# Encoder block on eight cores: another order in the front, with two loads issued sooner

## What was changed

Six edits. On the SyncE queue the two loads of the positions stand behind the first block of x in place of the fourth. The GpSimd queue starts the loads of the input projection when block 2 of the second tile of x has landed (`xl10`), in place of block 5 (`xl13`). The fourth tile's squares and sums stand in two halves around the first group's query latents, and its logarithm and exponential (`xr(3)`) follow them, ahead of the squares of those latents, which become an entry of their own (`qs`). Before, its second half stood around the first gated pair of tile 2. The fourth tile's `xn` and its modulation `h` are moved forward in the list, `h` in two halves.

```diff
--- before.py
+++ after.py
@@ -182,9 +182,13 @@
         out(("kr", g))
         F.append(("rope", g))
 
+    def qs(g, i):
+        square(("qa", g, i))
+        F.append(("qs", g, i))
+
     def qa(g, i):
-        square(("qa", g, i))
         out(("qa", g, i))
+        qs(g, i)
 
     def qst(g):
         out(("qst", g))
@@ -238,28 +242,32 @@
         kr(b)
         if a == 0:
             xs(3, range(4))
-        out(("qa", a, 0))
-        if a == 0:
+            out(("qa", 0, 0))
             xm(3, range(4))
-        square(("qa", a, 0))
-        qa(a, 1)
+            xs(3, range(4, 8))
+            out(("qa", 0, 1))
+            xm(3, range(4, 8))
+            xr(3)
+            qs(0, 0)
+            qs(0, 1)
+        else:
+            qa(a, 0)
+            qa(a, 1)
         small("kn", a, (0,))
         qst(a)
         small("kn", a, (1,))
         if a == 0:
-            xs(3, range(4, 8))
             pairs(2, (0,))
-            xm(3, range(4, 8))
-            xr(3)
+            do("xn", 3, range(4))
             small("kn", 0, (2, 3))
             small("v", 0, (0, 1))
-            do("xn", 3, range(4))
+            do("xn", 3, range(4, 8))
             small("v", 0, (2, 3))
-            do("xn", 3, range(4, 8))
+            do("h", 3, range(4))
             qa(1, 0)
             qa(1, 1)
             pairs(2, (1,), lambda: qst(1))
-            do("h", 3, range(8))
+            do("h", 3, range(4, 8))
             do("dg", 0, (0, 1))
             small("kn", 1, (0, 1))
             n = 2
@@ -639,7 +647,7 @@
             e.dma_start(out=vecs, in_=vecs_d).then_inc(s["vecs"], 16)
             for c in range(8):
                 e.dma_start(out=xs[0][:, c, :], in_=x_d[c, :, gcol(0)]).then_inc(s["xl%d" % c], 16)
-                if c == 3:
+                if c == 0:
                     e.dma_start(out=ropi[64:128, 0, :], in_=bass.AP(pos_h, 0, [[0, 64], [1, 1024]])).then_inc(s["pos"], 16)
                     e.dma_start(out=pos2[64:128, :], in_=bass.AP(pos_h, 1024, [[0, 64], [1, 1024]])).then_inc(s["pos"], 16)
             e.wait_ge(s["md2"], 16)
@@ -698,7 +706,7 @@
 
             for i in range(4):
                 e.dma_start(out=kTm[:, 4 * i:4 * i + 4, :, :], in_=wada_d[4 * i:4 * i + 4].rearrange("j p k m -> p j k m")).then_inc(s["md%d" % i], 16)
-            e.wait_ge(s["xl13"], 16)
+            e.wait_ge(s["xl10"], 16)
             for i in (1, 5, 2, 6, 3, 7, 4, 8, 0):
                 if i == 0:
                     e.wait_ge(s["xl5"], 32)
@@ -1044,9 +1052,10 @@
                     b = T.bank[label][0]
                     e.activation(out=kT[0:64, 2 * label[2], gcol(g)], in_=bank(b, 0, 64), func=AF.Identity).then_inc(s["kna"], 1)
                     e.activation(out=kT[0:64, 2 * label[2] + 1, gcol(g)], in_=bank(b, 64, 128), func=AF.Identity).then_inc(s["fr%d" % b], 1)
-                elif kind == "qa":
-                    need(T.full(label))
-                    square(label, bank(T.bank[label][0]))
+                elif kind == "qs":
+                    qa = ("qa", g, label[2])
+                    need(T.full(qa))
+                    square(qa, bank(T.bank[qa][0]))
                 elif kind == "rq":
                     rstd(("qst", g), rs[0], T.free(("qa", g - 1, 1)) if g else ("xh", 24), 4.0)
                 elif kind == "cv":
```

## What the kernel has to compute

```python
h = rms_norm(x, g_norm_mix) * (1 + scale_m) + shift_m      # scale, shift, gate from silu(c) @ w_ada + b_ada
q_a, kv_a, k_rope, conv_in, gate_logits = split(h @ w_in)  # 256, 128, 32, 1024, 2048 columns
q = rms_norm(q_a, g_q_a) @ w_q_up                          # 8 heads, 64 + 32 rotary
k_nope, v = split(rms_norm(kv_a, g_kv_a) @ w_kv_up)
y_a = attention(q, [k_nope, rope(k_rope)], v) @ w_attn_o   # rope by positions
u, u_gate = split(conv_in)
z = depthwise_conv_31(u * sigmoid(u_gate)) + b_dw
y_b = silu(layer_norm(z)) @ w_conv_out
x = x + gate_m * ((sigmoid(g_a) * y_a + sigmoid(g_b) * y_b) @ w_out)
h2 = rms_norm(x, g_norm_ffn) * (1 + scale_f) + shift_f
x = x + gate_f * ((silu(h2 @ w_gate) * (h2 @ w_up)) @ w_down)
return rms_norm(x, g_final)
```

## Baseline

| | before |
|---|---|
| median (lowest to highest) of 3 runs | 1207.76 us (1207.62 to 1208.07) |
| profiled execution, time and span | 1208.06 us, span 1206.5 us |
| spans of the eight cores | 1203.7 to 1206.5 us |
| TensorE matmul, busy | 1109.0 us (92%) |
| VectorE / ScalarE / GpSimd, busy | 583.8 / 541.6 / 169.4 us |
| chain that ended last | PE 83%, ACT 6%, DMA 4%, issue 3%, DVE 3% |
| TensorE busy, first four of 40 slices, in tenths | 1, 4, 9, 7 |

### Profiler output for the unedited kernel

How to read it: one execution, slowest core, us unless ns; L and a number is a source line. 1 busy time by engine, 2 the same in 40 slices (tenths; PEclk the granted TensorE clock), 3 DMA queues, 4 the chain that set the end, 5 groups by cost and what they waited for, 6 DMA issues and landing times.

```text
span 1206.5 us, 17351 instructions; the slowest of 8 cores (1203.7 to 1206.5 us)
## 1 busy us (share of the span) xinstructions
PE 1109.0 (92%) x5205; PEld 480.0 (40%) x5308; DVE 583.8 (48%) x726; ACT 541.6 (45%) x709; POOL 169.4 (14%) x320
## 2 busy tenths in 40 slices
PE   1497899889999999999989999999999989999995
PEld 0243344333443333444434444444444434444442
DVE  4617764698556765444543443112734443443114
ACT  1546375899999999222631111113222721111111
POOL 1116410000110000211111111111111111111100
PEclk9998999999999999999989999999999989999998
DMA  9886130001433236845535555455993545545514
GB/s 170 159 178 132 26 61 9 10 18 27 70 52 65 36 69 159 126 76 79 70 44 89 78 72 76 69 76 95 204 214 56 70 70 80 79 72 75 75 26 139
DMA packets 68165, 100.98 MB, mean 84 GB/s; under 512 B 20848, under 2 KB 26480, under 8 KB 68080
## 3 DMA queue, kind: packets, MB, share of 16 engines
q0 software_dynamic: 39872, 68.99, 38.1%
q1 hardware_dynamic: 28208, 30.88, 9.7%
HBM read 153.21 MB, written 8.39 MB: 134 GB/s over the span
## 4 chain that ended last, share of the span: by engine, by line
PE 83%; ACT 6%; DMA 4%; issue 3%; DVE 3%; SPq 0%; DVEq 0%; ACTq 0%; POOL 0%; POOLq 0%
PE psb L963 24%; PE psb L763 20%; PE psb L975 12%; PE psb L891 9%; PE psb L909 7%; PE psb L826 5%; DMA KV<-w_ada_c 3%; PE psb L870 3%; ACT U L1067 2%; PE psb L920 1%; ACT xha L1067 1%; PE psb L796 1%; DMA U<-x_t 1%; DVE U L1343 1%; ACT U L1084 1%
## 5 line engine op out<-in xcount | busy, mean ns | idle before, releaser
L1067 ACT ACTIVATE U<-psb 128x1024 bf16<-128x1024 f32 x171 | 169.7, 1021 | 9.7 <-PE psb L891 9.3
L891 PE MATMUL psb<-U,KV 128*128 128x512 bf16 x500 | 149.0, 377 | 11.9 <-ACT U L1067 6.1
L963 PE MATMUL psb<-U,KV 128*128 128x512 bf16 x659 | 149.6, 383 | 6.0 <-ACT U L1084 5.2
L1004 ACT ACTIVATE tt<-psb 128x512 f32<-128x512 f32 x93 | 55.5, 597 | 213.4 <-PE psb L963 117.1
L1309 DVE RECIPROCAL tt<-psb 64x512 f32<-64x512 f32 x32 | 107.4, 3355 | 72.6 <-PE psb L909 72.4
L963 PE MATMUL psb<-U,wr 128*128 128x512 bf16 x503 | 115.7, 385 | 5.8 <-ACT U L1084 5.2
L1330 DVE SCALAR_TENSOR_TENSOR U<-psb,small,U 128x512 f32<-128x512 f32 x64 | 48.0, 750 | 150.4 <-PE psb L975 123.9
L963 PEld LDWEIGHTS psb<-U,KV 128*128 128x128 bf16 x672 | 66.1, 98 | 87.7 <-issue 10.4
L909 PE MATMUL psb<-U,KV 128*128 128x512 bf16 x333 | 99.6, 378 | 0.9 <-ACT U L1067 0.4
L1067 ACT ACTIVATE xha<-psb 128x1024 bf16<-128x1024 f32 x85 | 86.8, 1021 | 3.8 <-PE psb L891 3.5
L1093 ACT ACTIVATE U<-U 128x512 bf16<-128x512 f32 x32 | 20.1, 629 | 135.1 <-DVE U L1330 135.1
(11 more groups left out here) (173 smaller groups left out, 1412.1 us busy)
## 6 DMA issues: line engine op xcount, KB each, us to landing
KV<-w_gu_c POOLq DMA_DIRECT2D x42, 256.0 KB, 4.9
U<-x_t SPq DMA_DIRECT2D x32, 256.0 KB, 6.7
wr<-w_ada_c POOLq DMA_DIRECT2D x32, 256.0 KB, 6.1
U<-x_t SPq DMA_DIRECT2D x16, 512.0 KB, 13.9
wr<-w_gu_c POOLq DMA_DIRECT2D x32, 256.0 KB, 4.6
out<-U SPq DMA_DIRECT2D x32, 256.0 KB, 4.5
KV<-w_ada_c POOLq DMA_DIRECT2D x4, 1024.0 KB, 30.9
KV<-w_gate_c POOLq DMA_DIRECT2D x16, 256.0 KB, 5.6
```

The costliest lines, as they stand in the source:

```text
L891: m = e.matmul(bank(2 * (N % 2) + i), kT[:, hd, kt * 128:(kt + 1) * 128], qT[:, hd, :], start=True, stop=True)
L963: m = e.matmul(bank(b), w[:, k, :], m2T[:, k, hcol(g)], start=(k == 0), stop=(k == 7))
L1004: e.activation(out=tiles[i], in_=bank(T.bank[label][0]), func=AF.Tanh, scale=0.5).then_inc(s[sem], 1)
L1067: e.activation(out=pT[N % NPT], in_=PSB[N % 2][:, :], func=AF.Exp, scale=ATTN_SCALE).then_inc(s["exp"], 1)
```

## Expected

TensorE was taken to set the pace from about 57 us on, almost without a gap to the end. Terms 1.5 + 3.3 + 1.5 + 0.5 = 6.8 us gave 1201.0 us, range 1197.5 to 1204.8.

## On the chip

About level: a run takes 0.3% less time than it did.

| | before | changed |
|---|---|---|
| median (lowest to highest), 9 runs each | 1208.03 us (from 1207.13) | 1204.59 us (1203.7 to 1205.87) |
| ratio to before, 95% interval | | 0.997 (0.996 to 0.998) |
| profiled execution, span of the slowest core | 1206.5 us (core 0) | 1203.1 us (core 5) |
| spans of the eight cores, profiled execution | 1203.7 to 1206.5 us | 1199.8 to 1203.1 us |
| span, mean of the cores of all undisturbed executions | 1203.9 us (29) | 1201.1 us (9) |

What follows compares the result with a forecast made beforehand.

Steps and rivals of the forecast that it cites:

- The start: Input projection's first products: weights landing 2 to 3 us earlier, limited by ScalarE's modulation of tile 1; 1.5 us gained.
- The positions: Positions' loads issued earlier on the queue: only bring forward work already waiting for x and the modulation; nothing counted.
- The second group's latents: Middle of the front: the 3.41 us logarithm wait goes, query sums wait about 2 us; start about 3.3 us sooner.
- The query products: Middle of the front: sixteen products at half clock take 5.19 us, about 3.5 at full clock; 1.5 us shorter.
- The wait for the fourth tile's modulation: TensorE's second wait, 3.00 us: shrinks little, behind a table load and with half the modulation behind the gated pair; 0.5 us.
- the gap before the query sums: New TensorE wait behind ScalarE's squares, logarithm and exponential: about 2 us; might lower the clock; within 0.2% given 0.07.

## Afterwards

### Why the prediction was half right

The forecast was 1201.0 us, 6.8 us faster; the kernel took 1204.59, 3.4 us faster. The direction, the main source and the range held. The sum was twice too large.

**Main cause of the measured gain.** The reordered list makes the gain: alone, with both queues as before, it took 1204.44 us against 1207.83 (ratio 0.997); the two queue edits alone took 1208.29 (0.9999), nothing gained. In the trace, the fourth tile's sums and logarithm, moved ahead, take away a wait of 3.41 us of TensorE and the half clock (granted at 0.50, the 1.2 GHz level, from 112 to 117 us on core 0) that followed it. The clock is the larger part. New waits, 1.92 us ahead of the query sums and 1.81 us for a gated pair, stand where the old one was, so that core 0 waits 4.72 us in place of 5.09 ahead of the second group's latents, 0.4 us less; but its sixteen query and four value products run 2.5 us shorter at full clock. On the mean of all undisturbed executions the granted clock rose from 0.986 to 0.9878: times the span, an estimate, 2.2 of the 2.8 us that the mean core gained.

Moving the sums is not enough by itself. With the fourth tile's norm and modulation left at their old places in the list the kernel took 1207.47 us against 1207.53. Its one trace shows the 3.41 us wait gone too, so that account is not the whole: on the mean of the cores this kernel gained 0.6 us, and the norm and modulation moved forward add 2.1 us.

**The start, forecast 1.5 us: nothing in the time.** I read a wait of 3.03 us for the projection weights on core 0, the slowest of the profiled execution, and took it for the kernel's. Cores 0, 3, 5 and 6 of that execution waited 3.0 to 3.1 us and started these products at 55.7 to 56.6 us, but cores 1, 2, 4 and 7 started at 52.3 to 53.3, held for 1.2 to 1.6 us by the weights (1 and 7) or by tile 0's modulation (2 and 4), so they had little to win. It was a late execution besides: its eight spans average 1205.4 us, the 29 others 1203.9. With both loads issued sooner TensorE starts 2.4 us earlier on the mean of the cores, but then all eight cores catch up with ScalarE's modulation of tile 1, as I had said, and 0.8 us is left at the first key/value product. Where TensorE starts early it takes products from that at 0.70 us each with 0.33 us of idle before each, and the clock can fall behind it: in one core of the kernel with the queue edits alone it was granted at 0.77 from 54 to 60 us, and 89 products took 21.05 in place of 19.37 us.

**The positions, forecast nothing: right, and if anything a small cost.** The second half of the angles waits for the first sine, which stands behind tile 0's last square on ScalarE; VectorE idled 12.01 us there. With the positions' loads ahead, that last block was taken 1.7 us later on core 0. (On the mean of the eight cores the first sine started at 33.7 us before and at 34.3 us after.) With them put back the kernel took 1203.97 us, which is not clear of 1204.59.

**The second group's latents, forecast 3.3 us sooner by the order: 2.0 us.** On core 0 they moved from 114.81 to 110.65 us, 4.16 us, of which 2.14 us is the start, which another execution may not have. I had foreseen a wait of about 2 us ahead of the query sums (1.92 us measured) but not one for the gated pair of tile 2. Its tanh stands on ScalarE behind two logarithms, two exponentials, two squares, the key evictions and a table load of 1.28 us, and TensorE waited another 1.81 us for the bank. With the squares put ahead of the logarithm the first wait was gone, the second 1.41 us (with a new one of 0.71 us for the query norm), no clock fell there, and the kernel took 1202.62 us.

**The query products, forecast 1.5 us shorter: right.** They took 3.61 in place of 5.19 us.

**The wait for the fourth tile's modulation, forecast 0.5 us: nothing gained.** The reason I gave for its shrinking little was right, but it did not shrink at all: 3.05 us after 3.00, since the second half stands behind a norm and a gated pair on VectorE. It is the largest term left. With that half ahead of them the wait was 0.28 us, the clock stayed full, and the kernel took 1201.02 us: the stretch from the second group's latents to the first convolution product fell from 53.4 to 49.2 us, 2.8 us of it the wait and the rest the clock behind it. The rest has a second witness: with the squares ahead of the logarithm, three cores kept the full clock behind the same wait and took 51.9 us for that stretch, where the other five took 53.0 to 53.3.

**The steps that failed.** Three terms of the sum make up 3.3 of the 3.4 us that are missing: the start (1.5 us counted, nothing measured), the second group's latents (3.3 counted, 2.0 measured, for the gated pair's wait) and the fourth tile's modulation (0.5 counted, nothing measured). One thing more had no price: the prediction said that the clock might fall again in the gap before the query sums, but the sum took that gap as time only. In the profiled execution it fell there on cores 2 and 5 (granted at 0.83 from 100 to 106 us on core 5), and sixteen products took 5.30 in place of 3.61 us. Core 5 was the slowest. Between the first key/value product and the first convolution product the change saved about 3.6 us where the clock held (82.2 to 78.6 us) and about 2 us where it fell. The mean of all cores and executions, 1203.9 to 1201.1 us or 2.8 us, lies between the two. That the measured time lies inside the stated range is in part its width: its upper end is 0.2 us away.

The Trainium skill (TensorE: Matmul & The Clock Gate, Part 1: The HAM clock gate) says that the unit which grants the clock looks at TensorE's activity in free-running windows, so that the moment of a switch shifts from run to run. The traces fit that, without proving it: the same instructions behind the same idle time of 1.92 us kept the clock on six cores and lost it on two.

The Trainium skill (ScalarE: Activation LUTs, What ACT_TABLE_LOAD costs) gives about 1283 ns for a table load and about 1380 ns more for a drain. The load of 1.28 us agrees; the drain is not seen here. On core 5 of the kernel with the squares ahead of the logarithm the eviction before the load ends at 106.64 us, the load begins at 106.66, and the tanh starts at 107.95, 1.29 us after it.

What stays open: in which stretch, with the norm and modulation at their old places, so many more cores lost clock (a mean granted clock of 0.986 or less in 42 of 80 cases, against 8 of 72), and why.

### What to carry to other kernels

Read a wait on every core before pricing its removal, and what the engine meets next: the 3 us that four of eight cores waited for the weights were worth nothing in the time. When a long wait is cut into shorter ones on the same engine, price each new one twice, once as time and once with the clock it may lose behind it, and on eight cores reckon with the slowest being one of those that lose it. If the order of a shared list is changed for one engine's sake, follow the chain of the helper engine (here ScalarE: two norms, evictions, a table load) to the next result that TensorE needs; that is where the wait comes back.

### What the runs showed of the hardware

- A wait of 1.92 us of TensorE between short groups of products was followed by a fall of the clock on some cores and not on others, with the same instructions: 16 products in 5.30 or in 3.61 us. It fell on 2 of 8 cores in the changed kernel, on 5 of 8 with the modulation moved ahead, on 1 with the list alone, on 3 with the positions put back and on 3 with the norm and modulation at their old places. With the squares ahead and the wait gone it fell on none.
- A wait of 3.05 us was followed by a fall on all eight cores of the changed kernel (granted at 0.72 to 0.87 from 120 to 126 us), and on five of eight with the squares ahead.
- Products fed one per 0.70 us, with 0.33 us idle before each, were followed by a slower group of 87 to 89 products, 21.01 to 21.06 us, on three cores, one with the queue edits alone and two with the squares ahead. Each had taken five products in this way; the cores that had taken one to four needed 19.37 us.
- With the norm later and one more half tile of modulation behind a gated pair, the wait is 4.00 in place of 3.05 us and the mean span of the cores 1203.2 in place of 1201.1 us (timed in different jobs): about twice the wait's difference. The mean granted clock, 0.9869 in place of 0.9878, accounts for the other half by my estimate.
